# Wider banded score groups, separate projection banks, an earlier logarithm and a four-group opening of the output projection

**Trace summary.** The page is one execution under the profiler, slowest core; times in us unless marked ns, Lnnn a source line. Parts: engine busy times, 40 slices in busy tenths (PEclk is TensorE's granted clock), DMA queues, the critical chain, the costliest instruction groups (busy, mean ns, idle before and its releaser), DMA issues.

```text
span 3963.4 us, 67405 instructions; the slowest of 8 cores (3930.1 to 3963.4 us)
## 1 busy us (share of the span) xinstructions
PE 3672.5 (93%) x23251; PEld 1988.0 (50%) x23251; DVE 1783.3 (45%) x3252; ACT 2093.0 (53%) x3186; POOL 171.1 (4%) x250
## 2 busy tenths in 40 slices
PE   7768998889999999999999999999999999999998
PEld 3434534444455545555456454564545655455653
DVE  3265442554445543454433544425444254533353
ACT  4252542735457344854449454494544964449833
POOL 0010001000010000100000000000000000000000
PEclk9889999999999999999999999999999999999999
DMA  9846998378971888337861466402464024551043
GB/s 170 148 88 118 169 184 180 73 143 174 225 170 45 181 200 205 92 79 190 213 205 41 113 164 219 145 25 96 142 205 146 19 71 160 178 170 35 27 143 122
DMA packets 106471, 542.35 MB, mean 137 GB/s; under 512 B 10784, under 2 KB 12064, under 8 KB 70176
## 3 DMA queue, kind: packets, MB, share of 16 engines
q1 hardware_dynamic: 62688, 341.97, 25.8%
q0 software_dynamic: 26208, 163.03, 25.4%
q10 hardware_dynamic: 17248, 33.03, 2.6%
HBM read 630.76 MB, written 70.25 MB: 177 GB/s over the span
## 4 chain that ended last, share of the span: by engine, by line
PE 79%; ACT 6%; DMA 6%; issue 4%; DVE 4%; ACTq 0%; DVEq 0%; SPq 0%; POOL 0%; POOLq 0%
PE psall L764 26%; PE psall L783 14%; PE psall L914 6%; PE psall L898 5%; PE psall L1065 4%; PE psall L941 3%; PE psall L1080 3%; DMA wring<-wall 3%; PE psall L832 3%; PE psall L1093 3%; PE psall L745 2%; DMA outT<-U 2%; ACT ftmp L1165 2%; ACT ftmp L1167 1%; PE psall L860 1%
## 5 line engine op out<-in xcount | busy, mean ns | idle before, releaser
L764 PE MATMUL psall<-hT,wring 128*128 128x512 bf16 x5248 | 1143.7, 380 | 22.2 <-DVE U L1518 12.3
L764 PEld LDWEIGHTS psall<-hT,wring 128*128 128x128 bf16 x5248 | 513.9, 98 | 647.2 <-issue 34.4
L783 PE MATMUL psall<-U,wring 128*128 128x512 bf16 (+1 forms) x3344 | 627.0, 347 | 17.4 <-DMA wring<-wall 16.7
L1513 DVE TENSOR_TENSOR ftmp<-ftmp,psall 128x512 f32<-128x512 f32 x352 | 242.1, 688 | 622.1 <-ACT ftmp L1259 622.1
L783 PEld LDWEIGHTS psall<-U,wring 128*128 128x128 bf16 x3344 | 327.7, 98 | 297.9 <-issue 23.1
L1254 ACT ACTIVATE ftmp<-psall 128x512 f32<-128x512 f32 x352 | 210.2, 597 | 467.6 <-PE psall L764 418.1
L914 PE MATMUL psall<-qz,akT 128*128 128x512 bf16 (+3 forms) x1152 | 329.9, 362 | 17.3 <-DVE U L1563 9.4
L1329 ACT ACTIVATE U<-psall 128x1024 bf16<-128x1024 f32 (+3 forms) x322 | 291.9, 951 | 30.7 <-PE psall L914 20.2
L1205 ACT ACTIVATE U<-x_sb 128x512 bf16<-128x512 f32 x104 | 65.6, 630 | 408.8 <-DVE x_sb L1527 392.4
L1518 DVE TENSOR_TENSOR U<-ftmp,psall 128x512 bf16<-128x512 f32 x352 | 242.0, 687 | 75.8 <-DMA outT<-U 37.8
L1257 ACT ACTIVATE ftmp<-ftmp,sm 128x512 f32<-128x512 f32 x352 | 254.4, 723 | 34.1 <-ACT ftmp L1254 1.5
(11 more groups left out here) (162 smaller groups left out, 4282.9 us busy)
## 6 DMA issues: line engine op xcount, KB each, us to landing
wring<-scr SPq DMA_DIRECT2D x159, 1024.0 KB, 6.4
wring<-wall POOLq DMA_DIRECT2D x91, 1024.0 KB, 13.5
wring<-scr SPq DMA_DIRECT2D x78, 704.0 KB, 4.8
wring<-scr SPq DMA_DIRECT2D x57, 768.0 KB, 4.3
wring<-wall POOLq DMA_DIRECT2D x50, 704.0 KB, 9.8
scr<-wring SPq DMA_DIRECT2D x31, 1024.0 KB, 12.3
wring<-wall POOLq DMA_DIRECT2D x39, 768.0 KB, 7.7
outT<-U ACTq DMA_DIRECT2D x28, 512.0 KB, 8.5
```

The lines of the kernel that those rows point to most:

```text
L764: mm = e.matmul(ps[b][:, :], Wv(i, ((2 * (fc % 2) + part) * 8 + kc) * 128, 128), hT[:, kc, :], start=(kc == 0), stop=(kc == 7))
L783: mm = e.matmul(ps[b][:, cols], Wv(i, fc * 128, 128), hid(fc)[:, cols], start=(fc == 0), stop=(fc == NFC - 1))
L1513: e.tensor_tensor(out=sg, in0=sg, in1=bank_of(kg)[:, :], op=ALU.mult).then_inc(*release(kg))
```

**Old kernel.**

| | value |
|---|---|
| median of three runs | 3960.13 us (3957.4 to 4316.96) |
| profiled execution | 3965.14 us, span 3963.4 us on the slowest core |
| TensorE matmul busy | 3672.5 us, 93% |
| ScalarE busy | 2093.0 us, 53% |
| VectorE busy | 1783.3 us, 45% |
| mean granted TensorE clock, slowest core | 0.979 |
| last tile, 3720 to 3755 us (most of stage B) | TensorE busy 29.72 of 35.00 us, ScalarE 26.37, VectorE 21.66, granted clock 0.90 |
| last tile, 3814 to 3836 us (output projection) | TensorE busy 17.64 of 22.00 us, granted clock 1.00 |

**Computes.**

```python
x = x + 0.5 * swiglu(rmsnorm(x))                  # 4096 tokens, width 1024, hidden 2816
h = rmsnorm(x)
aq, ak, av, bq, bk, bv, cq = split(h @ w_in)      # queries and keys normalised, aq and ak rotated
o_a = diff_attention(aq, ak, av)                  # 4 heads, block-causal
o_b = chunk_band_attention(bq, bk, bv, rel_bias)  # 8 heads: own chunk of 64 and the 8 before it
o_c = memory_attention(cq, mk, mv)                # 4 heads, 256 memory tokens
gates = sigmoid(h @ w_gate + b_gate)              # three gates of width 1024
y = sum_i gates_i * (o_i @ w_branch_i)
x = x + y @ w_out
x = x + 0.5 * swiglu(rmsnorm(x))
x = rmsnorm(x)
```

**Modification.** Stage B joins narrow key blocks, so that each group fills 512 columns: blocks (0, 2), (1, 6), (3), (4) and (5, 7) of the eight that a tile sees, and (4), (5, 7), (6) in the first tile. A tile then has 20 groups instead of 32. The values come two groups later instead of three, the ticks of the tails and the plan of the fill matmuls are refitted, and the last head's tail on VectorE has one pause fewer. The projections draw their banks from three rotations, one each for projections, norm statistics and rotations. ScalarE computes one small logarithm right behind the gates. The output projection opens four groups with six matmuls each before the last two gated sums are needed, instead of three with seven.

```diff
-    ERING, BRING, BLAG = 7, 5, 3
+    ERING, BRING, BLAG = 7, 5, 2
...
-        for k in range(32):
-            plan[rest[k * len(rest) // 32]] += 1
-        return plan + [3, 3, 3] + [6, 8, 8, 8, 6, 4]
+        for k in range(35):
+            plan[rest[k * len(rest) // 35]] += 1
+        return plan + [3, 3] + [6, 8, 8, 8, 6, 4]
...
+    def b_groups(t):
+
+        j0, out = 4 * t - 4, []
+        for members in ((4,), (5, 7), (6,)) if t == 0 else ((0, 2), (1, 6), (3,), (4,), (5, 7)):
+            at_col, group = 0, []
+            for m in members:
+                group.append((j0 + m, at_col))
+                qlo, qhi, _, _ = b_cols(t, j0 + m)
+                at_col += (qhi - qlo + 1) * 128
+            out.append((group, at_col))
+        return out
...
         def projections(t):
-            nb = Around((3, 7, 0, 1, 2, 5, 6, 4))
+            nb, stat, turned = Rotation((3, 4, 0, 1)), Rotation((2, 7)), Rotation((5, 6))
...
         def a_tail(t, h, nb):
-            for _ in range(11):
+            for _ in range(11 if h < 3 else 10):
                 yield
...
         def b_tail(t, cc, side):
-            for _ in range(10):
+            for _ in range(7):
                 yield
...
+                for j, col in group:
+                    _, _, c0, c1 = b_cols(t, j)
+                    for part in range(2):
+                        mm = e.matmul(ps[b + part][:, col:col + c1 - c0], bkT[:, cc, (j % 8) * 128:(j % 8 + 1) * 128],
+                                      padded(4 + cc, part)[:, c0:c1], start=True, stop=True, skip_group_check=True)
                 mm.then_inc(*filled(key))
...
-            for dc in range(3):
-                part(dc, 0, range(7))
+            for dc in range(4):
+                part(dc, 0, range(6))
             for k, (dc, hf) in enumerate(WO_GROUPS):
-                part(dc, hf, (7,) if k < 3 else range(8))
+                part(dc, hf, (6, 7) if k < 4 else range(8))
...
-                e.activation(out=b_exp(n)[:, :, 0:c1 - c0], in_=psall[:, b:b + 2, 0:c1 - c0], func=AF.Exp,
+                e.activation(out=b_exp(n)[:, :, 0:cols], in_=psall[:, b:b + 2, 0:cols], func=AF.Exp,
                              scale=0.125).then_inc(*release(key))
...
         def gates(t):
             for c in range(EARLY, 24):
                 gate(t, c)
+            e.activation(out=sm[:, 12:13], in_=one_ap, func=AF.Ln)
...
-            if h == 3:
-                yield
             q.wait_ge(*at("olam", t, h))
...
         def b_tail(t, cc):
-            for _ in range(4):
+            for _ in range(2):
                 yield
```

More of the change, by code:

```diff
@@ L319, in take @@
         return b
[L323 to L331, removed]
 class Side(Rotation):
@@ L486, in early_plan @@
     def early_plan(t):
-        nb = 4 * len(b_blocks(t))
-        per = nb // 4
+        per = len(b_groups(t))
+        nb = 4 * per
         plan = [0] * nb
@@ L606, in b_cols @@
         return qlo, qhi, (qlo - 4 * t) * 128, (qhi - 4 * t + 1) * 128
+    def b_groups(t):
[8 more added lines that the diff above has]
+        return out
     def b_order(t):
-        return [(cc, j) for cc in range(4) for j in b_blocks(t)]
+        return [(cc, g) for cc in range(4) for g in range(len(b_groups(t)))]
     def square(n, kc):
@@ L806, in first_halves @@
                              start=(kc == 0), stop=(kc == 7), skip_group_check=True)
-            nb.kept = b
         def projections(t):
-            nb = Around((3, 7, 0, 1, 2, 5, 6, 4))
+            nb, stat, turned = Rotation((3, 4, 0, 1)), Rotation((2, 7)), Rotation((5, 6))
             slot = {}
@@ L839, in projections @@
                     key = ("rt", t, step - 3)
-                    q.wait_ge(*vacant(key, b := nb.take()))
+                    q.wait_ge(*vacant(key, b := turned.take()))
                     q.wait_ge(*released(("pj", t, step - 3)))
@@ L845, in projections @@
                     key = ("hs", t, step - 1)
-                    q.wait_ge(*vacant(key, b := nb.take()))
+                    q.wait_ge(*vacant(key, b := stat.take()))
                     q.wait_ge(*at("hsq", t, step - 1))
-                    if JOBS[step - 1] == BY_HALVES[-1]:
-                        nb.kept = None
                     e.matmul(ps[b][:, :], C(JOB_CM[JOBS[step - 1][0]]), sqh[:, FM.index(step - 1) % 2, :],
                              start=True, stop=True).then_inc(*filled(key))
-            assert b == 2
         def banded_values(t):
@@ L966, in attention_b @@
             q.wait_ge(*at("bones"))
+            per = len(b_groups(t))
             def weighted(n):
[L969 to L974, removed]
+                cc, g = order[n]
+                group, _ = b_groups(t)[g]
+                if g == 0:
+                    q.wait_ge(*vacant(("bO", t, cc), 0))
+                    q.wait_ge(*beside(("bO", t, cc), 1))
                 q.wait_ge(*released(("pj", t, JOB["bv", 3])))
-                q.wait_ge(*at("bE", t, cc, j))
+                q.wait_ge(*at("bE", t, cc, g))
                 for half in range(2):
[L978 to L987, removed]
+                    for j, col in group:
+                        qlo, qhi, _, _ = b_cols(t, j)
+                        for qb in range(qlo, qhi + 1):
+                            o, c = (qb - 4 * t) * 65, col + (qb - qlo) * 128
+                            mm = e.matmul(ps[half][:, o:o + 65], b_exp(n)[:, half, c:c + 128],
+                                          bvc[:, j % 8, 2 * cc + half, 0:65],
+                                          start=(g == 0 and j == group[0][0] and qb == qlo),
+                                          stop=(g == per - 1), skip_group_check=True)
+                mm.then_inc(*sig("bpv", t, cc, g))
+            for n, (cc, g) in enumerate(order):
+                group, _ = b_groups(t)[g]
+                key = ("bS", t, cc, g)
                 q.wait_ge(*at("padded", t, 4 + cc))
@@ L991, in attention_b @@
                 q.wait_ge(*beside(key, b + 1))
-                for part in range(2):
-                    mm = e.matmul(ps[b + part][:, 0:c1 - c0], bkT[:, cc, (j % 8) * 128:(j % 8 + 1) * 128],
-                                  padded(4 + cc, part)[:, c0:c1], start=True, stop=True)
+                for j, col in group:
+                    _, _, c0, c1 = b_cols(t, j)
+                    for part in range(2):
+                        mm = e.matmul(ps[b + part][:, col:col + c1 - c0], bkT[:, cc, (j % 8) * 128:(j % 8 + 1) * 128],
+                                      padded(4 + cc, part)[:, c0:c1], start=True, stop=True, skip_group_check=True)
                 mm.then_inc(*filled(key))
@@ L998, in attention_b @@
                 tick(tails)
-                if cc == 1 and j == order[-1][1]:
+                if cc == 1 and g == per - 1:
                     while last:
@@ L1005, in attention_b @@
                     weighted(n - BLAG)
[L1006 to L1009, removed]
+                if g == per - 1:
+                    tail = b_tail(t, cc, side)
+                    next(tail)
+                    tails.append(tail)
             for n in range(len(order) - BLAG, len(order)):
@@ L1359, in attention_b @@
             order = b_order(t)
-            for n, (cc, j) in enumerate(order):
-                _, _, c0, c1 = b_cols(t, j)
-                key = ("bS", t, cc, j)
+            for n, (cc, g) in enumerate(order):
+                group, cols = b_groups(t)[g]
+                key = ("bS", t, cc, g)
                 if n >= BRING:
                     q.wait_ge(*at("bpv", t, *order[n - BRING]))
-                q.wait_ge(*full(("bS", t, cc, j)))
+                q.wait_ge(*full(key))
                 b = V.bank[key][0]
-                e.activation(out=b_exp(n)[:, :, 0:c1 - c0], in_=psall[:, b:b + 2, 0:c1 - c0], func=AF.Exp,
+                e.activation(out=b_exp(n)[:, :, 0:cols], in_=psall[:, b:b + 2, 0:cols], func=AF.Exp,
                              scale=0.125).then_inc(*release(key))
                 tick(last)
-                if cc == 1 and j == order[-1][1]:
+                if cc == 1 and g == len(b_groups(t)) - 1:
                     while last:
@@ L1376, in attention_c @@
         def attention_c(t, due):
-            first = 4 * len(b_blocks(t)) + BLAG
+            first = 4 * len(b_groups(t)) + BLAG
             for c in due(first - 1):
@@ L1458, in pad @@
             if s >= 2:
-                j = (4 * t + 3) if s < 6 else b_blocks(t)[-1]
-                q.wait_ge(*full(("aS", t, s - 2, j) if s < 6 else ("bS", t, s - 6, j)))
+                q.wait_ge(*full(("aS", t, s - 2, 4 * t + 3) if s < 6 else ("bS", t, s - 6, len(b_groups(t)) - 1)))
             elif t == 0:
@@ L1659, in b_tail @@
             bo = V.bank[key][0]
-            q.wait_ge(*at("bpv", t, cc, 4 * t + 3))
+            q.wait_ge(*at("bpv", t, cc, len(b_groups(t)) - 1))
             pair = psall[:, bo:bo + 2, 0:260].rearrange("p h (a c) -> p h a c", c=65)
@@ L1686, in attention_b @@
             q.wait_ge(*at("btexp"))
```

(27 more changed lines are left out.)

**Estimate beforehand.** TensorE, busy 93% of the span, was taken to bound the kernel. Banded stage 28, first tile 2, early logarithm 10, opening 2, banks minus 5: 37 us less, so 3923 us, range 3896 to 3948 us.

**After the run.** New time over old: 0.9959, so close to no change.

The changed kernel takes 0.9959 of the time of the kernel before (95% interval 0.9942 to 0.9976): 16 us less.

The account below looks back on a forecast made before the run.

Parts of the forecast that it names:

- Wide groups: Banded stage: 32 exponentials per tile cut to 20, same TensorE work; 28 us over seven tiles plus 2 us in the first.
- the size put on the banded stage: Banded stage, 37 us per tile before, put at 33: 4 us less per tile, 28 us over seven tiles.
- The first tile: Banded stage of the first tile: forecast to give 2 us.
- The order of events: Banded stage: first early gate after the fourth group, last head's logarithm after the seventh, so three table loads instead of one.
- The place of the wait: Banded stage: TensorE's wait expected at the turn (L875), behind gate and exponential.
- Projection banks: Projections and the stage after: third and fourth key jobs reuse banks sooner, next stage starts freer; minus 5 us together.
- Early logarithm and opening: Output projection: 1.28 us of load out of a 2.10 us TensorE wait, 10 us over 8 tiles; new opening, 2 us.
- the forecast of 0.2 us per tile: Output projection opening: six matmuls in four groups instead of seven in three moves about 0.2 us per tile, 2 us.
- the way slower that was named: Two extra loads and later turn stop TensorE over 6 us per tile, clock falls longer, banks cost too: about 3975 us.

**Why the prediction missed: the gain came, but less than half of it.**

The forecast was 3923 us, 37 us less than before; the kernel gained 16 us (ratio 0.9959, 0.9942 to 0.9976). The main cause of the gain is the small logarithm behind the gates, which loads ScalarE's table before the output projection instead of in its middle. The output projection fell from 171.9 to 150.2 us over the eight tiles; without that logarithm it took 161.5 us, and the kernel 0.9980 of the time of the kernel before. The main cause of the missing part is the banded stage, which gave 12.1 us instead of 30, because the price of its three table loads per tile was put too low: with the early gates computed by a function of the table that is already loaded, the stage fell from 283.6 to 255.4 us.

1. *Wide groups, 30 us forecast, 12.1 us measured.* The step that failed is the size put on the banded stage, 33 us per tile in tiles 1 to 7 (numbered from 0), against 37 before: it measured 35.7. The first tile gave 3.1 us where 2 were put. The order of events was foreseen: the first early gate now comes before the last head's logarithm, so ScalarE's table changes three times per tile where it had changed once (24 loads of 1.28 us in the stage instead of 10). The place of the wait was not: the forecast named the turn of attention A's last head, and TensorE stops instead ahead of the turn of the first banded outputs, 2.37 us in the last tile, until the gate's tanh behind the third load is done. TensorE's idle time in the stage did not fall; as the mean of the cores it went from 54.8 to 56.9 us over the eight tiles. What was gained is busy time, 240.6 to 227.2 us, by denser matmuls and by a clock that fell less often (granted clock 0.91 in 39 of the 56 stages of tiles 1 to 7 before and in 17 after). With the same wide groups and no load at all in the stage, the idle time was 36.9 us. Loads count by place, not by number: with the first gate moved behind the logarithm, 14 loads fewer gave 7.6 us, because the fill then waited 2.43 us for the bank of that gate. How much of the 28.2 us belongs to the two loads that the change added stays open, since the kernel before had one load per tile too. With the old narrow groups put back, the banded stage took 293.2 us, but the kernel 0.9965 of the time of the kernel before, so a gain of the wide groups in the total is not shown. The Trainium skill, page "ScalarE: Activation LUTs", section "Table sets: the hidden batching unit", advises to batch activations by table set and puts tanh with exp in one set and ln with exp in another; the loads in these traces agree.

2. *Projection banks, 5 us of loss forecast together with attention A, 10.6 us measured* (12.8 us lost, 2.2 us gained). That a key job would find its bank taken was right, the size was not. With four banks for the jobs, TensorE waits 1.90, 1.68 and 2.56 us in a tile for VectorE to release the banks of the key jobs, after square, logarithm, exponential and scaling; the whole net loss had been put at 5 us over eight tiles. Eight matmuls behind the third wait take 2.61 us instead of 1.89, so the clock falls too. Elsewhere in the stage the separate banks remove one wait of 1.28 us, three of 0.68 and some shorter ones, which leaves 2.2 us per tile in most tiles. With the old banks put back alone, the projections took 440.6 us instead of 452.5, attention A 620.3 us instead of 613.6, and the kernel 0.9947 of the time of the kernel before.

3. *Early logarithm and opening, 12 us forecast, 21.7 us measured.* The load of 1.28 us in a wait of TensorE was priced rightly and the clock was left out. The price was read from the last tile, where TensorE stood 2.10 us, and that is the one tile in which the matmuls behind the wait ran at full speed on all eight cores. In the other tiles they ran slower in 35 of 56 stages; in tile 6 TensorE stood 2.38 us, and the next sixteen matmuls took 3.46 us instead of 2.06. In the changed kernel it stands 0.82 us and the clock does not fall behind it in any tile. With the old opening the output projection took 151.7 us instead of 150.9 on the same cores, so the forecast of 0.2 us per tile holds for the opening beside the early logarithm. The two overlap. With the new opening and no early logarithm the wait was 2.10 us as before, and slower matmuls followed in 7 of 64 stages; with either one the clock stays up in most tiles. The forecast added the two prices as if each stood alone.

The errors had different signs: 18 us too much for the wide groups, 6 too little for the loss of the banks, 10 too little for the output projection, so they partly cancelled, and that was luck. The stage times add up to a gain of 25 us where the kernels differ by 16; each is from one execution. The measured 3941.26 and 3943.05 us lie inside the range of 3896 to 3948 us that was given, and the way slower that was named, a stage B that eats its whole gain, came true for a good half of it.

**What to carry to other kernels.**

When work of two activation tables shares a stage of ScalarE, moving one item past another can turn one table load into three. List the order of functions before and after the change, and put a dummy activation where the next real work still waits, to load its table early; here that gave 11.3 us in its stage, as much as regrouping a whole stage (9.6 to 12.1 us). Read the price of a wait in several tiles and on several cores: the last tile alone hid what the clock cost in the others. Before giving a stage fewer PSUM banks, follow one bank from its last matmul through every engine to its release, and compare that with the matmuls that are left before its next use. Price a wait of TensorE with the matmuls that run slower behind it: here a wait of 2.38 us cost another 1.4 us that way.

**What the runs showed of the hardware.**

- A table load takes 1.28 us and the next activation starts 1.29 us after the load began (3709.46 and 3710.75), with the load 0.03 us behind the end of the exponentials. The Trainium skill, page "ScalarE: Activation LUTs", section "What ACT_TABLE_LOAD costs", gives 1283 ns for the load, with which the trace agrees, and a further drain of about 1380 ns for every switch, which this trace does not show.
- The length of a wait alone does not decide whether the clock falls from 2.4 to 1.2 GHz behind it. In the output projection the same wait of 2.10 us was followed by slower matmuls in 27 of 56 stages of the kernel before (all tiles but tile 6) and in 7 of 64 with the new opening, the wide groups and the separate banks but without the early logarithm. Behind 2.38 us (before, tile 6) it fell on all eight cores. In stage B of the changed kernel two cores stood the same 2.37 us in the same tile, with a granted clock of 1.00 on one and of 0.91 on the other. At the start of attention A it fell behind 1.22 us in one kernel and not behind 1.23 us in another with the same banks. What decides between them no run here shows.
- With one table load left in stage B, TensorE's wait for the bank of a gate (2.43 us) was as long as its wait behind the three loads had been (2.37 us).
